# RWKV chunk matrices as stacked 64x64 blocks, with the norms taken token by token

## The diff under test

The two subchunks of 64 tokens now lie on the two halves of the partitions, so that a head's matrices are two stacked 64x64 blocks instead of one 128x128 matrix; each product becomes two 64x64 products on different rows and columns of TensorE. The transpose of the triangle is computed as a product of its own, and the inverse keeps both orientations at its end without separate transposes of it. The key norm of all tokens is taken before the chunks, and the output norm of all tokens after them, beside the mLSTM. The loop over chunks is unrolled, and the second half of the heads runs 8 of 16 stages behind the first.

```diff
+RW_STAGES = 16
+RW_LAG = 8
+RW_ROUNDS = RW_STAGES * NG + RW_LAG
...
+        def in_rounds(half):
+
+            parts = [half(h) for h in range(2)]
+            for r in range(RW_ROUNDS):
+                if r < RW_ROUNDS - RW_LAG:
+                    next(parts[0])
+                if r >= RW_LAG:
+                    next(parts[1])
...
         def pe_rwkv(pe):
...
-                def mm4(n, lhs, rhs, step):
-                    for hh in range(4):
-                        mm = pe.matmul(bk(n)[:, hh, :], lhs[:, hh, :], rhs[:, hh, :], start=True, stop=True)
-                    mm.then_inc(*rp.step(step))
...
+                each = [(par, j, c) for par in range(2) for j in range(2) for c in range(2)]
+
+                def products(b_, off, lhs, rhs, start=True, stop=True):
+                    for par, j, c in each:
+                        k = key(par, j)
+                        mm = pe.matmul(ps[sub_rows[c], b_, off + k.start:off + k.stop], lhs(par, j)[sub_rows[c]],
+                                       rhs(par, j)[sub_rows[c]], start=start, stop=stop)
+                    return mm
...
-                mm4(1, b.d0t, b.d0, "d2")
-                mm4(2, b.d0, b.d0t, "d2t")
...
+                    products(Y, 0, d0t, d0)
+                    products(W, 0, d0, d0t).then_inc(*rp.step("d2"))
...
-                transposed(1, lambda hh: b.t8[:, hh, :], "t8t")
...
-                transposed(0, lambda hh: b.t16[:, hh, :], "t16t")
...
+                    after(rd, "t4")
+                    products(Y, 0, of(b.e8t), of(b.t4))
+                    products(W, 0, of(b.t4), of(b.e8t)).then_inc(*rp.step("t8"))
...
+                    after(ra, "z")
+                    products(Y, 0, of(b.tp8, 1), of(b.z))
+                    products(W, 0, of(b.z), of(b.tp8, 1)).then_inc(*rp.step("t16"))
...
         def dve_rwkv(dve):
...
-                v.reciprocal(b.knr, b.knr).then_inc(*rd.step("rinv"))
...
-                v.reciprocal(b.yr, b.yr).then_inc(*rd.step("vinv"))
...
-            with dve.Fori(0, NG) as g:
-                in_turn(half(0, g), half(1, g))
...
+            in_rounds(half)
...
+        def dve_rnorm(dve):
...
+            v.tensor_reduce(nsum, y, X_, ALU.add).then_inc(*rn_d.step("sum"))
...
+            v.tensor_tensor(y, y, bc(nsum, SUB), ALU.subtract).then_inc(*rn_d.step("yc"))
...
+            v.tensor_reduce(nvar, ysq.rearrange("p (k n) -> p k n", n=SUB), X_, ALU.add).then_inc(*rn_d.step("var"))
...
+            v.reciprocal(nvar, nvar).then_inc(*rn_d.step("ri"))
...
+            v.tensor_tensor(y, y, bc(nvar, SUB), ALU.mult).then_inc(*rn_d.step("yn"))
...
+            for k in range(4):
+                after(rn_p, f"t{k}")
...
+                v.scalar_tensor_tensor(yln[k % 2], ps[:, 4 + k, :], V("rln", k), bon_all[:, k, :], ALU.mult,
+                                       ALU.add).then_inc(*rn_d.step(f"l{k}"))
+                after(rn_d, f"l{k}")
+                v.tensor_tensor(ua[:, k, 1:TP + 1], yln[k % 2], gg[:, k, 0:TP], ALU.mult).then_inc(*rn_d.step(f"o{k}"))
...
         def pe_in0(pe):
...
+            for j in range(4):
+                pe.wait_ge(s_kka, j + 1)
+                for g in range(NG):
+                    at = (NG * g + j) * 2
+                    mm = pe.matmul(ps[:, 0, at:at + 2], ksq[:, j, L * g:L * g + L], C("ones64")[:, 0::SUB],
+                                   start=True, stop=True)
...
-            in_turn(one_step(pe_rwkv1(pe), pe_mlstm1(pe)), pe_mlstm(pe))
+            in_turn(one_step(pe_rnorm(pe), pe_rwkv1(pe), pe_mlstm1(pe)), pe_mlstm(pe))
```

More of the change, by code:

```diff
@@ L94, in shape_constants @@
     put("mean512", np.full((P, P), 1.0 / 512, f))
[L95 to L98, removed]
+    r64, c64 = row % SUB, i[None, :SUB]
+    near16 = r64 // 16 == c64 // 16
+    put("tri16", np.concatenate([near16 & (r64 < c64), near16 & (r64 > c64), r64 <= c64], 1).astype(f))
+    put("tri", np.concatenate([r64 < c64, r64 <= c64], 1).astype(f))
+    put("near", np.concatenate([(c64 // 16 % 2 == 1) & (r64 // 16 == c64 // 16 - 1),
+                                (r64 // 32 % 2 == 1) & (c64 // 32 == r64 // 32 - 1)], 1).astype(f))
+    put("ident64", (r64 == c64).astype(f))
     put("reset", np.broadcast_to((col % SUB != 0).astype(f), (P, P)))
@@ L187 @@
 FFN_CHUNKS = [CHUNKS["up0a"], CHUNKS["up1a"]]
[L190 to L198, removed]
+RW_DVE = ["cum0", "cum1", "kkn", "kp", "rt", "at", "kka", "bt", "kt", "ddd", "bon", "d2t", "t1", "me", "d4t", "t2",
+          "e8t", "t4", "t8t", "t16", "tt", "qp", "sh0", "x0", "mid", "sh1", "x1", "end", "y"]
+RW_ACT = ["p", "q", "tb", "raw", "d2", "d4", "av", "bk", "t8", "mv", "z", "zz", "w", "gh", "yd"]
+RW_POOL = ["rk", "rkw", "nn"]
+RW_PE = ["kn", "gram_b", "bonus", "d2", "gram_k", "d4", "t2", "av", "d8t", "t4", "bk", "t8", "mv", "z", "t16", "zz",
+         "tt", "w", "gh", "yd", "s0", "s1"]
+RW_STAGES = 16
+RW_LAG = 8
+RW_ROUNDS = RW_STAGES * NG + RW_LAG
+PIECES = 24
 def program(nc, stop=None, **dram):
@@ L434, in program @@
         mo = r0.take(NS + 1)
-        s_end = [r0.take(2, P) for _ in range(2)]
+        s_end = [r0.take(2, SUB) for _ in range(2)]
+        omka, rn, rn32 = r0.take(4), r0.take(32), r0.take(P)
+        nsum, nvar = r0.take(32), r0.take(32)
         crow, nmrow, nmtrow = tmp[0], tmp[1], rt
-        rwkv_space = Space([*[p[:, u:] for p, u in [(r[0], r[2]) for r in r0.free]], slot[0][:, :], slot[1][:, :]])
+        rwkv_space = Space([r[0][:, r[2]:] for n, r in enumerate(r0.free) if n != 2] + [slot[1][:, :]])
+        kkr = hbuf[1][:, half_b:half_b + 4 * TP].rearrange("p (j t) -> p j t", j=4)
+        ksq = hbuf[0][:, 1024:1024 + 4 * TP].rearrange("p (j t) -> p j t", j=4)
+        ytok = slot[0][:, 0:4 * TP].rearrange("p (g h j n) -> p g h j n", g=NG, h=2, j=2)
+        bon_all = slot[0][:, 4 * TP:8 * TP].rearrange("p (j t) -> p j t", j=4)
+        ysq = hbuf[1][:, half_b:half_b + 4 * TP]
+        yln = [ysq[:, k * TP:k * TP + TP] for k in range(2)]
         class RwkvBuffers:
@@ L446, in __init__ @@
                 pair = lambda ap: ap.rearrange("p (j t) -> p j t", j=2)
[L447 to L452, removed]
@@ L462, in __init__ @@
[L462 to L469, removed]
@@ new lines, in __init__ @@
+                self.bt, self.kt = r.take(2, P), r.take(2, P)
+                self.AR = r.take(2, 2, P)
+                self.ddd = r.take(4, 3 * SUB)
+                rows = r.take(12 * SUB)
+                self.btk = r.take(2, 4 * SUB)
+                self.nn, self.ME = [r.take(4, 2 * SUB) for _ in range(2)]
+                p1, p2 = [r.take(8 * SUB) for _ in range(2)]
+                t1, t2, t3 = [r.take(4 * SUB) for _ in range(3)]
+                self.rows, self.rkb = rows.rearrange("p (a n) -> p a n", a=3), pair(rows[:, 0:256])
@@ new lines, in __init__ @@
+                self.dq2, self.tp8, self.W = [twice(p1) for _ in range(3)]
+                self.dq4, self.tp16, self.GH = [twice(p2) for _ in range(3)]
+                self.qq, self.tb = pair(p1[:, 0:256]), pair(p1[:, 256:512])
+                self.cum, self.kka = pair(p2[:, 0:256]), pair(p2[:, 256:512])
+                self.kkn, self.kp = pair(t1), pair(t2)
+                self.t1, self.t4, self.z, self.tt, self.yb = [by_head(t1) for _ in range(5)]
+                self.t2 = by_head(t2)
+                self.e8t, self.zz = by_head(t3), by_head(t3)
@@ L474, in program @@
+                self.qp = t3.rearrange("p (c j n) -> p c j n", c=2, j=2)
+                self.sh, self.xs = r.take(2, SUB), r.take(2, SUB)
+                self.s_buf = [s_first, r.take(2, SUB)]
         halves_of_heads = [RwkvBuffers(rwkv_space, s_end[h]) for h in range(2)]
+        rows_of_ones = [b.ppx[:, :, :, 0:1].rearrange("p j c n -> p (j c) n") for b in halves_of_heads]
+        s_one, s_kk, s_kka, s_kkp = sem("ones_ready"), sem("keys_scaled"), sem("keys_squared"), sem("key_norms")
         def bk(b, n=4):
@@ L485, in mid @@
             return ap.unsqueeze(1).to_broadcast([ap.shape[0], k, ap.shape[1]])
-        rw = [part(f"rwkv_half{h}", dict(pe=RW_PE, dve=RW_DVE, act=RW_ACT, pool=RW_POOL)) for h in range(2)]
+        rw = [{k: Steps(sem(f"rwkv_half{h}_{k}"), names) for k, names in
+               [("pe", RW_PE), ("dve", RW_DVE), ("act", RW_ACT), ("pool", RW_POOL)]} for h in range(2)]
         s_zero, s_rs = sem("state_zeroed"), sem("rwkv_state_stored")
-        def rw_bank(h, n, k=4):
-            return ps[:, 4 * h + n, 0:k * P].rearrange("p (h t) -> p h t", t=P)
+        rw_first = lambda h: 4 * h
@@ L494, in uah, with by_sub, heads @@
+        def by_sub(ap):
+            return ap.rearrange("p j (c n) -> p j c n", n=SUB)
         def uah(arr, h, g):
-            return ua[:, 2 * h + arr:2 * h + arr + 2, ds(L * g + 1, L)]
+            return ua[:, 2 * h + arr:2 * h + arr + 2, L * g + 1:L * g + 1 + L]
         def th(x, h, g):
-            return x[:, 2 * h:2 * h + 2, ds(L * g, L)]
+            return x[:, 2 * h:2 * h + 2, L * g:L * g + L]
+        def heads(ap):
```

(250 more changed lines are left out.)

526 lines of the change are left out of this document (191 added, 335 removed).

## What the kernel has to compute

```python
heads = lambda t: t.astype(f32).reshape(Bsz, T, A_HEADS, A_HD)
kk = heads(k * W['rw_kk'][e])
kk = kk / jnp.maximum(jnp.sqrt(jnp.sum(kk * kk, axis=-1, keepdims=True)), 1e-12)
k = k * (1.0 + (a - 1.0) * W['rw_ka'][e])
rh, kh, vh, ah = heads(r), heads(k), heads(v), heads(a)
y, S_a = rwkv7_recurrence(S_a.astype(f32), rh, heads(decay), kh, vh, -kk, kk * ah)
bonus = jnp.sum(rh * kh * W['rw_rk'][e].astype(f32), axis=-1, keepdims=True) * vh
ya = (head_norm(y, W['rw_ln'][e], A_LN_EPS) + bonus.reshape(Bsz, T, A_W)) * g.astype(f32)

# rwkv7_recurrence, for each token:
sa = jnp.einsum('bhvk,bhk->bhv', S, a_t)
S = S * w_t[:, :, None, :] + sa[..., None] * b_t[:, :, None, :] + v_t[..., None] * k_t[:, :, None, :]
y_t = jnp.einsum('bhvk,bhk->bhv', S, r_t)
```

## The kernel as it stood

| what | value |
|---|---|
| time, median of 3 executions | 2279.83 us (2279.82 to 2286.61) |
| the profiled execution, own time | 2280.58 us |
| span of its profile | 2278.8 us |
| TensorE busy | 2045.9 us (90%) |
| VectorE busy | 1099.2 us (48%) |
| ScalarE busy | 690.4 us (30%) |
| GpSimd busy | 80.7 us (4%) |
| mean granted TensorE clock | 0.925 |

### Its profile

The page is one execution under the profiler, slowest core; times in us unless marked ns, Lnnn a source line. Parts: engine busy times, 40 slices in busy tenths (PEclk is TensorE's granted clock), DMA queues, the critical chain, the costliest instruction groups (busy, mean ns, idle before and its releaser), DMA issues.

```text
span 2278.8 us, 36907 instructions
## 1 busy us (share of the span) xinstructions
PE 2045.9 (90%) x15010; PEld 1860.7 (82%) x15010; DVE 1099.2 (48%) x1631; ACT 690.4 (30%) x963; POOL 80.7 (4%) x90
## 2 busy tenths in 40 slices
PE   8998667867667979999998999999999799999989
PEld 8996656756345869999997997666699799999988
DVE  5672676675554064224325665555662354234234
ACT  3233222122122143223324312333532333233222
POOL 0000110110000100000010000000001100000000
PEclk9999778978565989999999999999999999999999
DMA  5230000002000412222231322544423222222231
GB/s 196 92 92 13 1 0 0 0 0 97 19 1 1 167 47 92 93 92 92 92 107 50 113 91 101 191 171 174 158 92 93 74 65 92 91 90 88 91 102 56
DMA packets 44718, 186.70 MB, mean 82 GB/s; under 512 B 5480, under 2 KB 5992, under 8 KB 39272
## 3 DMA queue, kind: packets, MB, share of 16 engines
q1 hardware_dynamic: 44648, 185.72, 24.4%
HBM read 160.54 MB, written 25.16 MB: 81 GB/s over the span
## 4 chain that ended last, share of the span: by engine, by line
PE 81%; DVE 12%; ACT 3%; issue 3%; POOL 0%; DVEq 0%; DMA 0%; POOLq 0%; SPq 0%; ACTq 0%
PE ps L1962 53%; PE ps L1845 7%; PE ps L726 4%; PE ps L327 3%; PE ps L1910 1%; DVE h_a L1735 1%; PE ps L1920 1%; PE ps L1904 1%; PE ps L345 1%; DVE free L409 1%; PE ps L1522 1%; PE ps L1336 1%; PE ps L1900 1%; DVE rb L364 1%; PE ps L1857 1%
## 5 line engine op out<-in xcount | busy, mean ns | idle before, releaser
L1950 DVE TENSOR_TENSOR w_low<-slot,w_high 128x1024 fp32r<-128x1024 f32 x240 | 294.0, 1226 | 500.5 <-ACT w_high L1946 500.5
L1946 ACT ACTIVATE w_high<-slot 128x1024 fp32r<-128x1024 f32 x240 | 254.0, 1060 | 797.0 <-PE ps L1962 769.9
L1962 PE MATMUL ps<-x_high,w_high 128*128 128x260 f32 x1824 | 368.0, 283 | 0.2 <-issue 0.2
L1962 PE MATMUL ps<-x_high,w_low 128*128 128x260 f32 x1824 | 367.7, 283 | 0.0
L1962 PE MATMUL ps<-x_low,w_high 128*128 128x260 f32 x1824 | 367.2, 283 | 0.0
L1962 PE MATMUL ps<-hidden_high,w_low 128*128 128x260 f32 x1536 | 309.5, 283 | 0.0
L1962 PE MATMUL ps<-hidden_high,w_high 128*128 128x260 f32 x1536 | 309.4, 283 | 0.0
L1962 PE MATMUL ps<-hidden_low,w_high 128*128 128x260 f32 x1536 | 309.0, 283 | 0.0
L1962 PEld LDWEIGHTS ps<-x_high,w_high 128*128 128x128 f32 x1824 | 281.7, 189 | 0.9 <-issue 0.6
L1962 PEld LDWEIGHTS ps<-x_high,w_low 128*128 128x128 f32 x1824 | 281.4, 189 | 0.0
L1962 PEld LDWEIGHTS ps<-x_low,w_high 128*128 128x128 f32 x1824 | 280.6, 188 | 0.0
(11 more groups left out here) (588 smaller groups left out, 2580.9 us busy)
## 6 DMA issues: line engine op xcount, KB each, us to landing
slot<-in_w SPq DMA_DIRECT2D x240, 512.0 KB, 3.8
h_a<-in_rst SPq DMA_DIRECT2D x16, 1024.0 KB, 4.9
out_rst_o<-h_a SPq DMA_DIRECT2D x16, 1024.0 KB, 3.9
slot<-in_w SPq DMA_DIRECT2D x2, 2048.0 KB, 11.2
con<-in_con SPq DMA_DIRECT2D x1, 2126.0 KB, 16.4
h_a<-in_x SPq DMA_DIRECT2D x4, 520.0 KB, 5.5
h_a<-in_x SPq DMA_DIRECT2D x1, 2080.0 KB, 12.7
out_y<-h_a SPq DMA_DIRECT2D x8, 260.0 KB
```

The costliest lines, as they stand in the source:

```text
L1946: nc.scalar.activation(wh[c % 2], raw[c % 4], ACT.Copy).then_inc(s_wh, 1)
L1950: nc.vector.tensor_tensor(wl[c % 2], raw[c % 4], wh[c % 2].bitcast(F32), ALU.subtract).then_inc(s_wl, 1)
L1962: mm = pe.matmul(ps[:, 2 * par + hf, 0:HALF], w[c % 2][:, at], y(kt, hf), start=(start and kt == 0 and w is wh and y is x), stop=(stop and ...
```

## Forecast, written ahead of the run

TensorE (54 us a pass) with imperfect overlap was to bound the chunks: 55 us a pass, about 240 us, 76 us less; returning norms (18 and 6 us) left about 52 us net. Predicted 2220 us, range 2165 to 2268.

## Timing with the edit

New time over old: 0.9506, so faster.

The kernel takes 2168.89 us after the change (median of 4 executions, 2166.43 to 2171.20), against 2279.99 us before beside it: a ratio of 0.9506 (95% interval 0.9486 to 0.9526), 111 us less. The profiled execution took 2169.16 us, its span 2167.4 us.

The account below looks back on a forecast made before the run.

Parts of the forecast that it names:

- its own terms: Whole kernel: chunks 76 us less, minus some 18 us for output norms and 6 us for key norms, about 52 us net.
- the pace of the small products: RWKV chunks: some 430 small matmuls per half and chunk, 55 ns each, about 24 us; 54 us for both halves with wider products.
- side case: RWKV chunks: if the 64-column tiles pair better, TensorE needs 32 us a pass in place of 54 us.
- the stagger: RWKV chunks: halves eight stages apart, one multiplying while the other is copied out; 55 us a pass, half a pass to fill and drain.
- the relay of a half: RWKV chunks: handing over 16 stages bounds one half of the heads at some 34 us.
- what comes back: Outside the chunks: norms by token return some 18 us in the next stage, partly hidden, and key norms some 6 us before.
- The output norm: Stage after the chunks: norms by token return some 18 us, partly hidden beside mLSTM.
- The key norm: Before the chunks: key norms return some 6 us.
- the half clock all through: RWKV chunks: gaps leave the clock near half, 55 ns becomes 110 ns, a pass over 90 us, kernel near 2355 us; slower: chance 0.09.

## Afterwards

### Why the prediction was right in direction and short in size

The kernel took 2168.9 us; the forecast was 2220 us with a range of 2165 to 2268. The direction was right, and the measured time lies in the range, near its fast end. The size was off by about half: 111 us came off, 60 were forecast (52 by its own terms, and some more in case products ran well in pairs).

**The main cause.** The chunks of 128 tokens went from 315.0 to 184.7 us, which is more than the whole gain. Two parts carry most of it. With the same instructions in an order that leaves neighbours on one 64x64 quarter of TensorE, and no stagger of the halves, the chunks took 233.5 us; in the alternating order 179.9 us. So 54 us come from several quarters working at once. It shows on one set of 32 instructions that goes round all four quarters: four of them start together, and the set took 1.56 us, against 3.57 us with eight in a row on one quarter, both at half clock. By an estimate from the windows some 36 of the 54 us are the pace itself and some 18 us a shorter time at half clock. With the norm steps left out of the kernel before, its chunks took 265.0 us, so 50 us come from taking them out of the relay. Some 31 us more come from the rest of the new structure, whose parts were not told apart.

**The step that failed: the pace of the small products.** The forecast took 55 ns from start to start, worked out 54 us of TensorE for a pass (one chunk, both halves of the heads) from it, expected 55 us a pass, and kept 32 us of TensorE as a side case. Its 55 ns came from products that send 128 columns through weights 64 columns wide, on the two column halves of TensorE in turn. Most of the new products send only 64 columns, through 64x64 weights, on two quarters in turn: they start 29 ns apart at full clock (32 in 0.93 us). The new products that do send 128 columns, also through 64x64 weights on two quarters in turn, start 55 ns apart (16 in 0.88 us), just as in the forecast's row. So the term was mis-sized by the columns; two products were at work at a time in its row as well. TensorE is busy for 36 to 38 us a pass, a pass takes 43 us and not 55, and the chunks take 185 us where 240 were forecast. The Trainium skill, "TensorEngine Tiling (Array Packing)", section Key Properties, says that different tiles load weights and multiply in parallel; the trace agrees, with four instructions that start together on the four quarters.

**Credited wrongly: the stagger.** The forecast counted on the stagger so that one half multiplies while the other is copied out. With a stagger of 0 the kernel took 2160.7 us, 8 us less than with 8 stages. Two halves that alternate inside a stage already multiply while the other is copied. The stagger takes 2 us off a pass, by hiding the VectorE opening, and adds a fill and a drain. Overlap itself is needed: with one half after the other the kernel took 2263.2 us.

**Came out, in part by luck: the relay of a half.** 34 us for 16 stages was forecast; one half by itself took 34.8 us a chunk. The forecast showed no row for its 34 us, and the 34.8 us were measured at a granted clock of 0.74, which lengthens the TensorE steps in them.

**Off in opposite directions: what comes back.** The output norm was put at 18 us. From its first sum to its last transpose 18.2 us do pass, but the stage is 4.0 us longer, as steps of mLSTM are worked in between. The key norm was put at 6 us; the start of the chunks moved by 11.5 us. TensorE went through 3.5 us of tiny products, and its low-rank products, some 16 us after them, took 15.1 us at a granted clock of 0.66 where they had taken 10.7 at 1.00; the two make about 8 of the 11.5 us. What lowered the clock there is not shown.

**Did not happen: the half clock all through.** The forecast's way to a slower kernel was small products with gaps at half clock. The stretch it drew on, 0.61 with TensorE busy for 25.9 of 30 us, lay in a later stage and held 86 instructions, most of them with full 128x128 weights. The granted clock was 0.74 in the first pass and 0.88 to 1.00 in the others. With the halves one after the other it was 0.74 over the chunks, and the kernel was only 17 us faster than before, so the risk was there; with the halves overlapped, and no stagger, it was 0.86.

### What to carry to other kernels

Where block-diagonal matrices of 64 are multiplied as 128, store the blocks on the two partition halves and order the products so that neighbours use different quarters; look at the order of instructions first, as it alone was worth at least 54 us in 2200 here. When a pace is taken from a row of another product, check how many columns that product sends through: 64 in place of 128 halved it here. Before building a stagger between two independent streams, check whether alternating them in lockstep already covers the waits, and count the fill and the drain. Long reciprocals and norms inside a relay, where both halves wait for them, cost 12.5 us a pass here. Collected over all tokens, the output norm cost 4.0 us beside an independent stage; the start of the chunks, with the key norm now ahead of them, moved by 11.5 us.

### What was not expected of the hardware

The two blocks of one product write the upper and the lower half of the partitions of the same PSUM bank, and neighbours still start 29 ns apart at full clock (32 in 0.93 us). How that pace arises shows in the first 0.03 us of that set, in the timeline of TensorE after:

```profile
340.69 0.22 PE L726 MATMUL ps<-spare 64*64 64x64 f32 x2
```

Two instructions start together, one on each quarter, and the set runs at two every 0.06 us. The Trainium skill, "TensorEngine Tiling (Array Packing)", section Restrictions and Gotchas, has it that different row tiles cannot access one bank at the same time; for the products of the inverse, whose blocks also differ in their columns of TensorE, the 29 ns say otherwise, and the measurement decides here.

A product of only 2 columns with full 128x128 weights took 108 ns (32 in 3.47 us), hardly less than the 112 ns of one with 128 columns. The number of columns does not set the pace there; what does was not tested.
